# Three inner boundaries of a two-layer decoder trunk: another order of the norms, no zero products, the router in two halves

### What is the reference?

```python
for i in range(2):
    h = rms(x) * norm_mix_pre[i]
    # attention with forget gates (512 columns), causal pooling (256), diagonal state space (256)
    mixed = concat(three branches of h @ w_in[i], each with its own rms)
    x = x + rms(mixed @ w_out[i]) * norm_mix_post[i]
    h = rms(x) * norm_ffn_pre[i]
    if i == 0:                       # dense, inner width 2816
        f = (silu(h @ w_gate) * (h @ w_up)) @ w_down
    else:                            # top 2 of 8, inner width 3584
        top_v, top_i = top_k(h @ router, 2)
        f = sum over the two of softmax(top_v) * swiglu_expert(h)
    x = x + rms(f) * norm_ffn_post[i]
```

### What does the change do?

1. VectorE and GpSimd take all three boundaries in the order output norm 0, output norm 1, input norm 0, input norm 1. ScalarE's squares keep the order that they had, so counts on the semaphore of the squares get an order of their own.
2. The zero products around the transposes of the three inner boundaries are gone; ahead of the first mixer they stay, and after the router three are left of five.
3. At the third boundary the transposes fill two banks for each block, the copies are one of 512 columns on VectorE and one on ScalarE for each block, and router, top 2 and one-hot rows are done block by block.
4. The first dense slab is split ahead of the boundary, in another of the three buffers, and the second one's high part behind ScalarE's squares; the first expert slab's high part is cast ahead of the boundary, and its remainder and the gate weights come later.
5. The last dense unit writes its activations to `HTH`/`HTL`, and no longer waits for the buffers `DAH`/`DAL`.
6. GpSimd's rows of ones for the second mixer wait for the normalized `x` of both blocks; four head copies of ScalarE in the mixer go ahead of one cast.

```diff
@@ -499,10 +499,14 @@
...
-        boundary = [[(post, i + (not post), b) for post, b in
-                     (((True, 0), (True, 1), (False, 0), (False, 1)) if i == 1 else
-                      ((True, 0), (False, 0), (True, 1), (False, 1)))] for i in range(3)]
-        norm_order = [(False, 0, 0), (False, 0, 1)] + sum(boundary, []) + [(True, 3, 0), (True, 3, 1)]
+        both = [(True, 0), (True, 1), (False, 0), (False, 1)]
+        turns = [(True, 0), (False, 0), (True, 1), (False, 1)]
+        square_order = [(False, 0, 0), (False, 0, 1)]
+        norm_order = [(False, 0, 0), (False, 0, 1)]
+        for i in range(3):
+            square_order += [(post, i + (not post), b) for post, b in (both if i == 1 else turns)]
+            norm_order += [(post, i + (not post), b) for post, b in both]
+        norm_order += [(True, 3, 0), (True, 3, 1)]
         def norm_count(post, i, b):
@@ -510,12 +514,22 @@
...
         def half_squares(post, i, b, h):
-            return 2 * norm_order.index((post, i, b)) + h + 1
+            if i == 3 and post:
+                return 2 * len(square_order) + 2 * h + b + 1
+            return 2 * square_order.index((post, i, b)) + h + 1
...
+        def down_in(u):
+            return (HTH[:, 0:2, :], HTL[:, 0:2, :]) if u == DENSE_UNITS - 1 else (DAH, DAL)
+        def block_of(n):
+            return bank[n][:, :].rearrange("p (k t) -> p k t", k=4)
         def ht_before(i):
@@ -536,11 +550,7 @@
...
                     if b:
-                        if i == 2:
-                            for _ in range(halves):
-                                zero_bank(5, T)
-                        else:
-                            fill(halves)
+                        fill(halves)
                     pe.wait_ge(xn_done, TB * i + b + 1)
@@ -586,9 +596,9 @@
...
-                for _ in range(15 if l else 8):
+                for _ in range(0 if l else 8):
                     zero_bank(0, T)
-                norm_transpose(2 * l, 4 * l)
+                norm_transpose(2 * l)
@@ -797,19 +807,20 @@
...
             def dense():
-                fill(2)
-                norm_transpose(1, 12)
-                fill(2)
+                fill(0)
+                norm_transpose(1)
+                fill(0)
                 for m, (kind, u) in enumerate(DENSE_ORDER):
                     pe.wait_ge(slabs_used, BASE_DENSE + m + 1)
-                    hi, lo = WH[:, m % NSPLIT, :], WL[:, m % NSPLIT, :]
+                    hi, lo = WH[:, (m + 1) % NSPLIT, :], WL[:, (m + 1) % NSPLIT, :]
                     if kind == "d":
                         pe.wait_ge(dal_d, u + 1)
+                        dah, dal = down_in(u)
                         wh = hi.rearrange("p (j n) -> p j n", j=2)
...
                             for j in range(2):
-                                for n, (x_, w_) in enumerate(((DAH, wh), (DAH, wl), (DAL, wh))):
+                                for n, (x_, w_) in enumerate(((dah, wh), (dah, wl), (dal, wh))):
                                     for c in range(2):
@@ -839,15 +850,13 @@
...
                     for k in range(KT):
-                        if b == 0:
-                            ht_ready(3, k)
-                            if k == 0:
-                                ht_ready(3, 1)
-                        t = nc.tensor.matmul(bank[0][:, b * NE:(b + 1) * NE], HT[:, k, b * P:(b + 1) * P], rt[:, k, :],
+                        pe.wait_ge(ht_a if k >= 4 else ht_v, 4 * ht_before(3) + b + 1)
+                        t = nc.tensor.matmul(bank[6 + b][:, 0:NE], HT[:, k, b * P:(b + 1) * P], rt[:, k, :],
                                              start=k == 0, stop=k == KT - 1)
-                t.then_inc(lg_ps, 1)
-                fill(5)
-                pe.wait_ge(sel_done, 1)
+                    t.then_inc(lg_ps, 1)
+                for _ in range(3):
+                    zero_bank(5, T)
+                pe.wait_ge(sel_done, TB)
                 dst = bank[3]
@@ -973,8 +982,14 @@
...
             def experts():
-                fill(4)
-                norm_transpose(3, 13)
+                fill(0)
+                for b in range(TB):
+                    pe.wait_ge(xn_done, TB * 3 + b + 1)
+                    for k in range(KT):
+                        at = (k % 4) * P
+                        t = nc.tensor.transpose(bank[2 * b + k // 4][:, at:at + P], XN[:, b, k * P:(k + 1) * P], ident)
+                        if k % 4 == 3:
+                            t.then_inc(ht_tr, 1)
                 routing()
@@ -1035,22 +1050,24 @@
             def between(i, meanwhile=None):
...
                 load_gain(i)
-                for post, _, b in boundary[i]:
+                for post, b in both if i == 1 else turns:
                     if post:
...
                         square_x(i + 1, b)
-                        if b == 0 and meanwhile:
-                            meanwhile()
+                if meanwhile:
+                    meanwhile()
             def tiles(i):
+                if i == 3:
+                    for b in range(TB):
+                        act.wait_ge(ht_tr, 4 * i + 2 * b + 2)
+                        nc.scalar.copy(HT[:, 4:8, b * P:(b + 1) * P], block_of(2 * b + 1)).then_inc(ht_a, 1)
+                    return
                 gain = par(i // 2, "g_ffn" if i % 2 else "g_mix")
...
                     act.wait_ge(ht_tr, 4 * i + k // 2 + 1)
-                    if i == 3:
-                        nc.scalar.copy(HT[:, k, :], bank[k // 2][:, (k % 2) * T:(k % 2 + 1) * T]).then_inc(ht_a, 1)
-                        continue
                     nc.scalar.activation(HT[:, k, :], bank[k // 2][:, (k % 2) * T:(k % 2 + 1) * T], ACT.Identity,
@@ -1088,7 +1105,7 @@
...
                     act.wait_ge(dm_used, m - NSPLIT + 1)
-                nc.scalar.copy(WH[:, m % NSPLIT, :], RING[:, (BASE_DENSE + m) % NSLOT, :]).then_inc(dh_done, 1)
+                nc.scalar.copy(WH[:, (m + 1) % NSPLIT, :], RING[:, (BASE_DENSE + m) % NSLOT, :]).then_inc(dh_done, 1)
             def mixer(l):
@@ -1210,13 +1227,13 @@
...
                 t.then_inc(sg_done, 1)
-                high_mix(0)
                 copy_head(4)
...
                 copy_head(7)
+                high_mix(0)
                 squares_out(0)
@@ -1228,7 +1245,11 @@
...
                     act.dma_start(GF, g_pre[:, :]).then_inc(gf_in, 16)
-                between(2 * l, None if l else lambda: high(0))
+                if l:
+                    high_part(0, 1)
+                else:
+                    high(0)
+                between(2 * l, None if l else lambda: high(1))
             def dense():
                 def silu_unit(u):
@@ -1239,7 +1260,6 @@
...
-                high(1)
                 gain = par(0, "g_ffn")
@@ -1314,7 +1334,7 @@
             def experts():
...
                 load_gain(3)
-                for n in range(1, NSPLIT + 1):
+                for n in range(2, NSPLIT + 1):
                     high_part(0, n)
@@ -1352,7 +1372,7 @@
...
                     v = STAT[:, 4 + b:5 + b]
-                    pool.wait_ge(sq_done, half_squares(post, i, b, 1) + (i == 3 and post and b == 0))
+                    pool.wait_ge(sq_done, half_squares(post, i, b, 1))
                     nc.gpsimd.tensor_scalar(v, STAT[:, 2 * b:2 * b + 1], STAT[:, 2 * b + 1:2 * b + 2], EPS, ALU.add, ALU.add)\
@@ -1362,11 +1382,6 @@
...
-            def mixer(l):
-                if l == 0:
-                    rstd(norm_order[0:2])
-                rstd(boundary[2 * l])
             def ones_rows(l):
@@ -1380,11 +1395,10 @@
...
             ones_rows(0)
-            mixer(0)
-            rstd(boundary[1])
-            pool.wait_ge(rstd_done, norm_count(False, 2, 1))
+            rstd(norm_order[0:10])
+            pool.wait_ge(xn_done, TB * 2 + 2)
             ones_rows(1)
-            mixer(1)
+            rstd(norm_order[10:14])
             pool.wait_ge(xg_zero, 16 * NE)
@@ -1427,12 +1441,14 @@
...
             def tiles(i, ks=(0, 1, 4, 5)):
+                if i == 3:
+                    for b in range(TB):
+                        dve.wait_ge(ht_tr, 4 * i + 2 * b + 1)
+                        nc.vector.tensor_copy(HT[:, 0:4, b * P:(b + 1) * P], block_of(2 * b)).then_inc(ht_v, 1)
+                    return
                 gain = par(i // 2, "g_ffn" if i % 2 else "g_mix")
...
                     dve.wait_ge(ht_tr, 4 * i + k // 2 + 1)
-                    if i == 3:
-                        nc.vector.tensor_copy(HT[:, k, :], bank[k // 2][:, (k % 2) * T:(k % 2 + 1) * T]).then_inc(ht_v, 1)
-                        continue
                     TS(HT[:, k, :], bank[k // 2][:, (k % 2) * T:(k % 2 + 1) * T], gain[:, k:k + 1], None, ALU.mult)\
@@ -1457,16 +1473,12 @@
...
-            def between(i, meanwhile=None):
-                for post, _, b in boundary[i]:
+            def between(i):
+                for post, b in both:
                     if post:
                         gain_out(i, b)
```

(46 more changed lines are left out.)

### What does the profiler show before the change?

The page is one execution under the profiler, slowest core; times in us unless marked ns, Lnnn a source line. Parts: engine busy times, 40 slices in busy tenths (PEclk is TensorE's granted clock), DMA queues, the critical chain, the costliest instruction groups (busy, mean ns, idle before and its releaser), DMA issues.

```text
span 1438.3 us, 17524 instructions
## 1 busy us (share of the span) xinstructions
PE 1410.7 (98%) x7044; PEld 1175.4 (82%) x7044; DVE 1233.2 (86%) x1273; ACT 884.1 (61%) x805; POOL 43.6 (3%) x51
## 2 busy tenths in 40 slices
PE   8999999999999999999999999999999999999997
PEld 6878999987878788888888888888888888888875
DVE  7986576645885999999999999999999999999997
ACT  4264444323264677777777777777777777777764
POOL 1001000002000200000000000000000000002000
PEclk9999999999999999999999999999999999999999
DMA  9506645541206799999999999999999999999991
GB/s 379 184 29 261 222 177 191 190 161 59 89 1 278 312 418 367 377 400 364 377 401 365 373 387 380 362 385 397 354 377 408 362 379 398 388 364 384 421 365 72
DMA packets 70679, 437.16 MB, mean 304 GB/s; under 512 B 7312, under 2 KB 15536, under 8 KB 20160
## 3 DMA queue, kind: packets, MB, share of 16 engines
q1 hardware_dynamic: 67616, 425.42, 76.6%
q10 hardware_dynamic: 1824, 6.36, 1.1%
q0 software_dynamic: 1152, 4.19, 0.7%
HBM read 424.90 MB, written 11.04 MB: 303 GB/s over the span
## 4 chain that ended last, share of the span: by engine, by line
PE 65%; issue 30%; POOL 2%; DVE 1%; DMA 1%; ACT 1%; SPq 0%; POOLq 0%; DVEq 0%; ACTq 0%
PE bank L915 37%; PE bank L889 18%; PE bank L561 2%; PE bank L948 1%; PE bank L568 1%; POOL RSTD L1363 1%; POOL STAT L1356 1%; PE bank L878 0%; DMA y_scratch<-YE 0%; DMA X<-x 0%; PE bank L846 0%; PE bank L713 0%; POOL YB L1398 0%; DVE WL L1876 0%; PE bank L528 0%
## 5 line engine op out<-in xcount | busy, mean ns | idle before, releaser
L1876 DVE TENSOR_TENSOR WL<-RING,WH 128x2048 fp32r<-128x2048 f32 x335 | 765.7, 2289 | 54.4 <-ACT WH L1269 44.3
L1269 ACT CAST WH<-RING 128x2048 fp32r<-128x2048 f32 x336 | 641.2, 1909 | 255.0 <-PE bank L915 192.2
L915 PE MATMUL bank<-WH,XGH 128*128 128x512 f32 x896 | 360.4, 402 | 0.8 <-DVE WL L1876 0.8
L915 PE MATMUL bank<-WH,XGL 128*128 128x512 f32 x896 | 350.8, 392 | 0.0
L915 PE MATMUL bank<-WL,XGH 128*128 128x512 f32 x896 | 349.2, 390 | 0.0
L915 PEld LDWEIGHTS bank<-WH,XGL 128*128 128x128 f32 x896 | 168.1, 188 | 37.3
L915 PEld LDWEIGHTS bank<-WH,XGH 128*128 128x128 f32 x896 | 168.2, 188 | 32.9 <-DVE WL L1876 1.4
L915 PEld LDWEIGHTS bank<-WL,XGH 128*128 128x128 f32 x896 | 168.7, 188 | 32.2
L889 PE MATMUL bank<-WH,ATH 128*128 128x512 f32 x448 | 138.6, 390 | 0.1
L889 PE MATMUL bank<-WL,ATH 128*128 128x512 f32 x448 | 138.3, 389 | 0.0
L889 PE MATMUL bank<-WH,ATL 128*128 128x512 f32 x448 | 138.2, 389 | 0.0
(11 more groups left out here) (275 smaller groups left out, 1431.1 us busy)
## 6 DMA issues: line engine op xcount, KB each, us to landing
RING<-w_moe SPq DMA_DIRECT2D x336, 1024.0 KB, 6.9
RING<-w_trunk SPq DMA_DIRECT2D x57, 1024.0 KB, 4.9
xg_scratch<-CST SPq DMA_DIRECT2D x8, 512.0 KB, 6.5
XT<-xg_scratch SPq DMA_DIRECT2D x7, 512.0 KB, 7.7
y_scratch<-YE ACTq DMA_DIRECT2D x7, 512.0 KB, 7.5
GB<-g_post ACTq DMA_DIRECT2D x4, 512.0 KB, 4.7
PAR<-params SPq DMA_DIRECT2D x1, 1920.0 KB, 13.9
CST<-consts SPq DMA_DIRECT2D x1, 1032.0 KB, 15.7
```

Of the source, the lines that this page charges most:

```text
L915: t = nc.tensor.matmul(bank[u % 2][0:SLOTS, :], x_[:, kt, :], w_[:, k, :], start=kt == 0 and o == 0, stop=kt == KT - 1 and o == 2)
L1269: nc.scalar.copy(WH[:, (n - 1) % NSPLIT, :], RING[:, (BASE_MOE + n - 1) % NSLOT, :]).then_inc(wh_done, 1)
L1876: TT(WL[:, (n - 1) % NSPLIT, :], RING[:, (BASE_MOE + n - 1) % NSLOT, :], WH[:, (n - 1) % NSPLIT, :].bitcast(F32), ALU.subtract).then_inc(s ...
```

### What were the times without the change?

| | before |
|---|---|
| median of 3 executions | 1441.02 us |
| the profiled execution | 1440.14 us, span 1438.3 us |
| TensorE busy | 1410.7 us (98%) |
| VectorE busy | 1233.2 us (86%) |
| ScalarE busy | 884.1 us (61%) |
| GpSimd busy | 43.6 us (3%) |
| mean granted clock of TensorE | 0.994 |
| mixer 0 / dense / mixer 1 / experts begin on TensorE | 9.86 / 136.27 / 336.06 / 471.35 us |

### What was expected?

At boundaries the chain through ScalarE, GpSimd and VectorE bounds, elsewhere TensorE. Terms -0.3 + 2, -3.0 + 2 and -3 gave -2.3 us, with 0.7 more -3.0: 1438.0 us, 1434.0 to 1443.0.

### Did it help?

The edit hardly moved the run time (+0.34%).

| | before | after |
|---|---|---|
| median | 1440.83 us (9 executions, 1439.16 to 1441.92) | 1445.20 us (9 executions, 1444.31 to 1447.23) |
| ratio to before, 95% interval | | 1.0034 (1.0025 to 1.0043) |
| span of the profiled execution | 1438.3 us | 1443.3 us |
| mean granted clock | 0.994 | 0.983 |

A forecast was written before the change was run, and what follows sets the result against it.

The forecast's parts named there:

- First boundary: Ahead of the dense stage: 0.3 us gained as block 1's gain product is freed, against 2 us lost to the clock.
- The clock's price: Without zeros TensorE runs at 0.50 for transposes and about 3 us behind: 2 us each at the first two boundaries.
- Second boundary: Dense stage to second mixer: 1.41 us buffer wait gone, 1.55 us back on the last norm; 2 us lost to clock.
- Third boundary: Second mixer to experts: first expert product 3 us earlier at the low clock, 5.9 at the high one.
- The new order frees 1.6 us: Third boundary: block 1's gain product starts some 1.6 us earlier without block 0's norm of 1.28 us in front.
- 0.7 us more: Added to the three boundaries' sum: some 0.7 us gained where the remainders hide part of the slow products.
- The other side: Clock low for 7 us behind each boundary, 3.5 us lost three times, third's gain gone: 1444.5 us; chance of slower 0.17.

### Why was the prediction wrong?

Forecast: 1438.0 us (1434.0 to 1443.0), likelier faster than not. Measured: 1445.20 us, 0.34% slower.

**Main cause.** At the third boundary TensorE, with no zero products left, idled for 7.2 us; its granted clock fell from 1.00 to 0.50 and stayed there for some 24 us, through the rest of the gap, transposes, router and a part of the gather, where the kernel before had 6.8 us of it. In a kernel whose second loss (below) was already undone, 15 zero products put back ahead of the transposes and 2 between the blocks, sized to the gaps, took the time from 1443.34 to 1438.17 us (ratios 1.0014 and 0.9983, 4.5 us). The 24 us begin at 446.8 us and end at 470.7 us in the profile after. The Trainium skill, page "TensorE: Matmul & The Clock Gate", under "Why this matters for your kernels", warns of idle gaps between bursts of matmuls for the same reason, and the trace agrees at every boundary: the gaps were of 6.6 to 7.6 us, and the clock fell in each. A gap was not needed, though: in the kernel before the clock fell at 458.5 us, 1.6 us into the router's products, with no wait over 0.3 us since the mixer's last product. How much of its low 24 us the kernel after owes to the gap and how much to the narrow products behind it, no run tells apart; with zero products in the gap the low time was 10.2 us or none.

**Second cause, which the prediction left out.** The gate weights, some 2 us of small VectorE operations, moved from a time in which VectorE was idle to a place between two remainder passes. TensorE waited 1.94 us for the third remainder, and its products in the next 4 us ran at a mean clock of 0.61. With the gate weights alone put back the kernel took 1443.34 us (2.9 us less by the ratios). The diff showed this move; the prediction put it at nothing and priced only what got shorter.

The steps, one by one:

- *First boundary, 0.3 us gained by the new order, 2 us lost to the clock.* The dense stage began 0.08 us later. From the end of the first mixer's products to the start of the last input norm it took 8.42 us, 7.77 before: the order gained nothing, as the first dense slab's split stood in front of the first gain product. What hid this is a mixer that ended 0.85 us earlier. The clock's price varied: it was back at 136.2 us in the profile after, just before the dense products began, and at 141.4 us in the profile of the kernel with the gate weights alone put back, whose dense stage took 2 us longer. These are the two stretches, in that order:

```profile
136.00:136.50 0.50, 0.14 (x1) 0.18 (x2) 0.50 (x2) 0.50 (x3) 0.00 (x0) 0.84 0.90 377
```

```profile
141.00:141.50 0.50, 0.50 (x5) 0.50 (x5) 0.50 (x2) 0.00 (x0) 0.00 (x0) 0.58 0.25 98
```

- *Second boundary, 3.0 us gained and 2 us lost.* The gains were right: the dense stage ended 1.6 us earlier and the last norm took 0.75 us instead of 2.30. The clock's price was 0.7 us and not 2 in that profile, so 2.5 us were left where 1 us was forecast. The memset beside which the norm took 2.30 us in the kernel before:

```profile
332.55 1.80 POOL L1375 MEMSET QA<- 2x2048 f32 x1
```

  The Trainium skill, page "SBUF — State Buffer", under "Who interferes with whom", says that in VectorE's two-port modes VectorE and GpSimd contend for a shared port pair, which one of them holds for a whole instruction while the other is blocked. The trace before fits that: the norm began at 332.60 us, 0.05 us behind the memset, which ran until 334.35, and ended at 334.90. In the kernel after the memset came behind the norm.
- *Third boundary, the first expert product 3 us earlier even at the low clock, which was to last for the transposes and some 3 us of work behind them.* This is the step that failed. The product came 1.44 us later, although the mixer before it ended 2.26 us earlier: 3.70 us lost within the boundary. Of these 0.60 us were lost by the end of the last input norm, 1.93 from there to the gather, and 1.17 from there to the first expert product. I had counted what the new order shortens, on stretches that were timed at the clock of before, and had taken the low clock for a small deduction. At the low clock transposes took 1.97 us for each block (1.09 before), the router 6.84 us (5.49, partly at 0.50; 3.64 at 1.00) and the gather 5.00 us (3.84).
- *The new order frees 1.6 us ahead of the transposes of the third boundary.* It did not: from the end of the mixer's products to the end of the last input norm it took 9.31 us, 8.71 before. The chain of waits of the kernel after shows why:

```profile
433.46 4.79 DMA RING<-w_moe
438.27 3.18 DMA GB<-g_post
441.47 0.70 DVE TMP L1466
```

  The gains are fetched by ScalarE's queue, and the first expert slab's cast now stands ahead of that fetch and waits for its own slab. So the first gain product came at 441.47 us, 3.05 us before the mixer's last product ended (5.45 us in the kernel before). ScalarE's squares kept their order, and those of block 1's output, behind block 0's, began 1.60 us after the mixer's end (0.04 before). What an earlier fetch would bring was not tried.
- *0.7 us more, where the remainders hide part of the slow products.* No run shows this term by itself.
- *The other side, named with 1444.5 us: the clock low for 7 us of full work behind each boundary, 3.5 us lost three times and the third boundary's gain with them.* That it came near the measured 1445.20 us is luck in part: with the gains of the first two boundaries (0.3 and 3.0 us) those terms add up to 1448.2 us and not to 1444.5. And the form was wrong: in the profile after the clock was low for 6.8 us at each of the first two boundaries, in part while TensorE waited, and for 24 us at the third, and the gate weights' 2.9 us were not in it.

What was right in the plan shows once both losses are undone. With the gate weights back and zero products sized to all three boundaries the kernel took 1437.53 us, 0.21% faster than before (ratio 0.9979, 0.9969 to 0.9988). From the end of the last input norm to the gather that kernel's profile took 10.6 us, 6.6 of them at 0.50, and the kernel before 12.3 us, 6.8 of them at 0.50: some 1.6 us for the router in two halves, the wider copies and two zero products fewer, which no run tells apart. With the clock at 1.00 throughout, in the kernel with zero products at the third boundary alone, it was 8.1 us.

### What carries over to other kernels?

Zero products in a gap are free as long as the next real product finds TensorE idle, and what they hold up is the clock of the work behind the gap. So price a gap by the work that would run at the low clock behind it, and not by its own length: here, after gaps of 6.6 to 7.6 us, the clock came back about when the next stage began, or 5 us into it, or 24 us after it had fallen. Size them from start-to-start times and not from record counts (float32 products left two records each here). When small operations are moved, look for the pass that they now stand in front of, and for a fetch that sits behind another operation's wait in the same queue.

### What did the runs show of the hardware?

- In the kernel after the clock was at 0.50 from 446.8 us on and did not come back during 16 us of a TensorE that was busy all the time (454 to 470 us of the kernel after, mostly transposes, 128x8 products and a few zero products); it came back at 470.7 us, 2.6 us into the gather's 128x128 products. In the kernel before it fell at 458.5 us, in the middle of the 128x8 products. A busy TensorE is not one at its full clock.
- When the clock falls or returns is not fixed by the program. Of one program's ten executions nine had a mean granted clock of 0.982 to 0.985 and one 0.990, and that one was 4.8 us below the median; with the same zeros at the third boundary the router ran at 1.00 in one profile and fell to 0.50 in another. The Trainium skill, page "TensorE: Matmul & The Clock Gate", under "What's actually happening", tells of slow products at a kernel's start whose number differs between runs of one kernel; this case shows the like in mid-kernel.
- The kernel after itself shows it: executions with a mean clock of 0.985 took 1444.3 to 1444.6 us, those with 0.981 and 0.982 took 1446.4 to 1447.2 us.
